# Small products between the k tiles of dense units 9 to 12, and three reorderings around the attention loop

**Trace summary.** One profiled execution on the slowest core, in us unless ns is written; L12 is line 12 of the kernel. 1 busy time (PEld: TensorE's weight loads), 2 busy tenths in 40 slices (PEclk: granted clock), 3 DMA queues, 4 the chain that ended last, 5 costly groups with the idle time before them and its releaser, 6 DMA issues.

```text
span 2491.6 us, 38495 instructions
## 1 busy us (share of the span) xinstructions
PE 2393.4 (96%) x13778; PEld 1943.3 (78%) x13778; DVE 1047.7 (42%) x1788; ACT 958.4 (38%) x1272; POOL 1048.5 (42%) x756
## 2 busy tenths in 40 slices
PE   8999998889999999999999899999999998999997
PEld 6777777768788888788887677778888776888886
DVE  4356565455555532322211856763333344322212
ACT  3245532233566632444422322224444523444321
POOL 3221240025455455455555534443333355555554
PEclk9899999999999999999999999999999998999999
DMA  5111120013232233223233222221222132223232
GB/s 155 60 43 43 51 77 3 4 68 101 84 100 93 93 109 101 93 93 100 93 101 102 96 76 69 79 83 64 81 84 76 60 101 67 93 93 101 93 102 92
DMA packets 60729, 204.18 MB, mean 82 GB/s; under 512 B 10940, under 2 KB 11708, under 8 KB 60380
## 3 DMA queue, kind: packets, MB, share of 16 engines
q1 hardware_dynamic: 55152, 196.45, 23.8%
q10 hardware_dynamic: 5488, 6.44, 0.9%
HBM read 200.76 MB, written 2.10 MB: 81 GB/s over the span
## 4 chain that ended last, share of the span: by engine, by line
PE 87%; DVE 9%; issue 2%; ACT 2%; DMA 0%; POOL 0%; DVEq 0%; ACTq 0%; SPq 0%
PE psum L388 85%; DVE rope_t L2286 2%; DVE qk_st L2285 2%; DVE rope_t L2278 1%; DVE qk_st L2288 1%; PE psum L572 1%; DVE blocks L1686 1%; PE psum L995 0%; DVE o_acc L1811 0%; ACT w_hi L1134 0%; DVE inv L1972 0%; DVE rst L1638 0%; DVE tmp L2207 0%; ACT zm L1394 0%; PE psum L685 0%
## 5 line engine op out<-in xcount | busy, mean ns | idle before, releaser
L361 POOL TENSOR_TENSOR w_lo<-raw,w_hi 128x512 fp32r<-128x512 f32 x732 | 1018.0, 1412 | 1417.4 <-ACT w_hi L1134 1417.3
L388 PE MATMUL psum<-h_hi,w_hi 128*128 128x512 f32 x2192 | 886.4, 404 | 30.1 <-DVE h_lo L1650 18.0
L388 PE MATMUL psum<-h_lo,w_hi 128*128 128x512 f32 x2192 | 861.6, 393 | 0.0
L1134 ACT ACTIVATE w_hi<-raw 128x1024 fp32r<-128x1024 f32 x366 | 386.2, 1056 | 798.5 <-PE psum L388 779.7
L388 PE MATMUL psum<-h_hi,w_lo 128*128 128x512 f32 x2192 | 552.5, 390 | 0.0
L388 PEld LDWEIGHTS psum<-h_hi,w_hi 128*128 128x128 f32 x2192 | 416.4, 190 | 140.3 <-issue 40.5
L388 PEld LDWEIGHTS psum<-h_lo,w_hi 128*128 128x128 f32 x2192 | 416.3, 190 | 88.7 <-issue 7.0
L388 PEld LDWEIGHTS psum<-h_hi,w_lo 128*128 128x128 f32 x2192 | 411.9, 188 | 87.8 <-issue 1.4
L388 PE MATMUL psum<-hid_hi,w_hi 128*128 128x512 f32 x528 | 209.6, 397 | 0.0
L388 PE MATMUL psum<-hid_lo,w_hi 128*128 128x512 f32 x528 | 207.4, 393 | 0.0
L1622 DVE TENSOR_TENSOR tmp<-psum,rst 128x512 f32<-128x512 f32 x100 | 69.1, 691 | 319.1 <-PE psum L388 318.7
(11 more groups left out here) (397 smaller groups left out, 2506.8 us busy)
## 6 DMA issues: line engine op xcount, KB each, us to landing
raw<-in_w SPq DMA_DIRECT2D x366, 512.0 KB, 3.2
x<-in_x SPq DMA_DIRECT2D x4, 512.0 KB, 6.0
x<-in_x ACTq DMA_DIRECT2D x1, 2048.0 KB, 7.8
out_y<-x SPq DMA_DIRECT2D x8, 256.0 KB, 2.1
mask<-in_mask ACTq DMA_DIRECT2D x1, 1536.0 KB
tmp<-in_cmp_w ACTq DMA_DIRECT2D x2, 512.0 KB, 5.9
masks<-in_masks ACTq DMA_DIRECT2D x1, 768.0 KB, 4.6
lora<-in_lora ACTq DMA_DIRECT2D x1, 512.0 KB, 4.3
```

Source lines behind the costliest of these rows:

```text
L361: pool.tensor_tensor(w_lo[:, g.slot, part], raw[:, g.slot, part], w_hi[:, g.slot, part].bitcast(F32), ALU.subtract).then_inc(sem("lo_ready ...
L388: return pe.matmul(out, lhsT, rhs, start=start, stop=stop)
L1134: act.activation(w_hi[:, g.slot], raw[:, g.slot], ACT.Copy).then_inc(sem("hi_ready"), 1)
```

**Old kernel.**

| what | before |
|---|---|
| time, median of 3 runs | 2498.26 us (2497.04 to 2499.57) |
| the profiled execution's own time | 2493.66 us |
| its span in the profile | 2491.6 us |
| TensorE matmul busy | 2393.4 us (96%) |
| VectorE, ScalarE, GpSimd busy | 42%, 38%, 42% |
| chain that ended last, by engine | TensorE 87%, VectorE 9%, ScalarE 2% |
| mean granted clock of TensorE | 0.985 |
| `lora<-in_lora`, from issue to landing | 4.3 us |

**Computes.**

```python
h = _rms_norm(x, norm_mix[l])
u = h @ w_in[l]
q, kc, vc, ks, vs, kw, vw, nsa_gl, rw, merge = _split(u, IN_SPLITS)
# NSA: q, k_slc and k_win are RMS-normed per head of 64
blocks = z.reshape(B, S, G, Dh)[:, tok] + pe[None, None, :, None, :]      # compress(z, pe, w1, w2)
hid = jax.nn.silu(jnp.einsum('bnlgd,lde->bnge', blocks, w1))
return jnp.einsum('bnge,ef->bgnf', hid, w2)
...
o = gb[..., 0:1] * o_cmp + gb[..., 1:2] * o_slc + gb[..., 2:3] * o_win     # three softmax attentions
# RWKV-7
z = z + mu * (z_prev - z)                                                  # token shift ("mix")
w = -jax.nn.softplus(-(w0 + jnp.tanh(wd) @ w_up).astype(f32)) - 0.5        # low-rank ("lora") products
a = jax.nn.sigmoid((a0 + ad @ a_up).astype(f32)); g = jax.nn.sigmoid(gd) @ g_up
```

**Modification.**

1. The compression's products, the query and key head sums and the key spread are no longer blocks: a function `beside(k)` puts an eighth of them behind each k tile's two high matmuls of units 9, 10, 11 and 12. Unit 8 runs ahead of the compression.
2. ScalarE and VectorE do their parts of the front in an order that fits this.
3. In the loop, `scale_part(t - 1)` stands ahead of `nsa_exp(t + 1)`, and `mix_previous(t - 1)` ahead of `nsa_max(t + 1)`.
4. Dense unit 16 of the merge part runs ahead of `nsa_back(15)`, in bank 0, in place of after it.

```diff
             def unit(g, o, hi, lo, ready=None, ks=range(8), start=0, stop=7, beside=None):
...
                     mm_hi(psum[:, o.slot], g.slot, k, hi[:, k], lo[:, k], k == start)
+                    if beside:
+                        beside(k)
...
-            for c in range(1, 8):
+            for c in range(1, 9):
                 nsa_unit(c)
-            (compression block) nsa_unit(8) (query sums block) nsa_unit(9)
+            def compress_rows(k):
+                if k == 0:
+                    pe.wait_ge(sem("cmp_in"), 64)
+                    pe.wait_ge(sem("blocks_ready"), 1)
+                for l in (2 * k, 2 * k + 1):
+                    for c in range(2):
+                        last = mm(hidden[half(c)], cmp_w1[:, c, l], row_pairs[:, c, l], l == 0, l == 15)
+                if k == 7:
+                    last.then_inc(sem("cmp_mm"), 1)
+            def query_sums(k):
+                if k == 0:
+                    pe.wait_ge(sem("head_squared"), 1)
+                n = k // 2
+                for b in (2 * (k % 2), 2 * (k % 2) + 1):
+                    last = mm(p2[:, 8 * n + 2 * b:8 * n + 2 * b + 2], sq_nsa[n][:, tok(b)], sel[:, 0:2])
...
+            nsa_unit(9, compress_rows)
+            nsa_unit(10, query_sums)
             pe.wait_ge(sem("cmp_act"), 1)
             (second compression products, 4 of 31 or 64 columns)
-            (key sums block) nsa_unit(10)
+            nsa_unit(11, key_sums)
             pe.wait_ge(sem("cmp_act"), 2)
             mm(p6[:, 64:64 + NC], blk64[:], k_cmp[:, 1, 0:NC]).then_inc(sem("cmp_mm"), 1)
-            nsa_unit(11)
             (transposes)
-            nsa_unit(12)
-            (key spread block)
+            nsa_unit(12, key_spread)
...
                 loop_part(t, 1)
                 nsa_pv(t)
+            loop_last = Index(A_UNITS + 16)
+            open_unit(loop_last)
+            pe.wait_ge(sem(f"freed{(loop_last + -1).slot}"), (loop_last + -1).half() + 1)
+            (24 matmuls of unit 16 into p0)
             nsa_back(15)
             pe.wait_ge(sem("nsa_out"), 16)
-            merge_unit(16)
             pe.wait_ge(sem("lora_in"), 16)
             pe.wait_ge(sem("rank_ready"), 1)
             lora_up(0)
 ScalarE
                 slc_copy(t, 1)
+                if 1 <= t <= R_TILES:
+                    scale_part(t - 1)
                 if t < 15:
                     nsa_exp(t + 1)
                 if t % 4 != 1:
                     high_part(loop_unit(t, unit_ended(t)) + 2)
-                if 1 <= t <= R_TILES:
-                    scale_part(t - 1)
 VectorE
                 win_copy(t, 1)
+                if 1 <= t <= R_TILES:
+                    mix_previous(t - 1)
                 if t < 15:
                     nsa_max(t + 1)
                 if t % 4 in (0, 3):
                     take_loop(t)
                 nsa_mix(t)
-                if 1 <= t <= R_TILES:
-                    mix_previous(t - 1)
```

More of the change, by code:

```diff
@@ L409, in open_bank, with unit @@
                     pe.wait_ge(sem(f"freed{o.slot}"), o.half())
-            def unit(g, o, hi, lo, ready=None, ks=range(8), start=0, stop=7):
+            def unit(g, o, hi, lo, ready=None, ks=range(8), start=0, stop=7, beside=None):
                 if ks[0] == 0:
@@ L473, in _, with nsa_unit, key_sums @@
             pe.wait_ge(sem("const_in"), 48)
-            def nsa_unit(c):
-                unit(Index(c), Index(c), h_hi, h_lo)
-            for c in range(1, 8):
+            def nsa_unit(c, beside=None):
+                unit(Index(c), Index(c), h_hi, h_lo, beside=beside)
+            for c in range(1, 9):
                 nsa_unit(c)
[L480 to L489, removed]
-                    last = mm(p2[:, 8 * n + 2 * b:8 * n + 2 * b + 2], sq_nsa[n][:, tok(b)], sel[:, 0:2])
-            last.then_inc(sem("head_sum"), 1)
-            nsa_unit(9)
+            def compress_rows(k):
[12 more added lines that the diff above has]
+                for b in (2 * (k % 2), 2 * (k % 2) + 1):
+                    last = mm(p2[:, 8 * n + 2 * b:8 * n + 2 * b + 2], sq_nsa[n][:, tok(b)], sel[:, 0:2])
+                if k == 7:
+                    last.then_inc(sem("head_sum"), 1)
+            def key_sums(k):
+                if k == 0:
+                    pe.wait_ge(sem("key_squared"), 1)
+                n, b = k // 4, k % 4
+                last = mm(p7[:, 8 * n + 2 * b:8 * n + 2 * b + 2], sq_nsa[4 + n][:, tok(b)], sel[:, 0:2])
+                if k == 7:
+                    last.then_inc(sem("key_sum"), 1)
+            nsa_unit(9, compress_rows)
+            nsa_unit(10, query_sums)
             pe.wait_ge(sem("cmp_act"), 1)
@@ L520, in _, with key_spread @@
             last.then_inc(sem("nsa_tm"), 1)
-            nsa_unit(12)
[L523 to L527, removed]
+            def key_spread(k):
+                if k == 0:
+                    pe.wait_ge(sem("key_rstd"), 1)
+                if k == 4:
+                    pe.wait_ge(sem("cmp_act"), 3)
+                n, bank, b = k // 4, (p5, p6)[k // 4], k % 4
+                for h in range(2):
+                    c = 32 + 8 * n + 2 * b + h
+                    last = mm(bank[half(h), tok(b)], rq[:, c:c + 1].to_broadcast([128, 64]), ident[:])
+                if k == 7:
+                    last.then_inc(sem("head_spread"), 1)
+            nsa_unit(12, key_spread)
             pe.wait_ge(sem("cmp_keys"), 3)
@@ L630, in _ @@
                 nsa_pv(t)
+            loop_last = Index(A_UNITS + 16)
+            open_unit(loop_last)
+            pe.wait_ge(sem(f"freed{(loop_last + -1).slot}"), (loop_last + -1).half() + 1)
+            for k in range(8):
+                mm_hi(p0, loop_last.slot, k, h_hi[:, k], h_lo[:, k], k == 0)
+            for k in range(8):
+                if k % 4 == 0:
+                    open_low(loop_last, k // 4)
+                last = mm_lo(p0, loop_last.slot, k, h_hi[:, k], k == 7)
+            last.then_inc(sem("unit_used"), 1)
             nsa_back(15)
@@ L1190, in _ @@
             square_u(4, 6)
+            high_part(Index(10))
+            square_u(5, 8).then_inc(sem("key_squared"), 1)
             act.wait_ge(sem("cmp_mm"), 1)
@@ L1197, in _ @@
             last.then_inc(sem("cmp_act"), 1)
-            high_part(Index(10))
-            square_u(5, 8).then_inc(sem("key_squared"), 1)
+            high_part(Index(11))
             act.wait_ge(sem("head_sum"), 1)
             act.activation(rq[:, 0:32], p2[:, 0:32], ACT.Sqrt, bias=eps, scale=1.0 / DH).then_inc(sem("head_root"), 1)
-            high_part(Index(11))
             act.wait_ge(sem("cmp_keys"), 1)
             act.activation(k_cmp[:, 1, 0:NC], k_cmp[:, 0, 0:NC], ACT.Square).then_inc(sem("cmp_act"), 1)
+            high_part(Index(12))
             act.wait_ge(sem("key_sum"), 1)
             act.activation(rq[:, 32:48], p7[:, 0:16], ACT.Sqrt, bias=eps, scale=1.0 / DH).then_inc(sem("key_root"), 1)
-            high_part(Index(12))
             act.wait_ge(sem("cmp_mm"), 3)
@@ L1695, in _ @@
             take_u(8)
+            take_u(9)
             dve.wait_ge(sem("head_root"), 1)
@@ L1700, in _ @@
             dve.tensor_scalar(q_neg[:], rq[:, 0:32], -(DH ** -0.5), None, ALU.mult).then_inc(sem("soft_step"), 1)
-            take_u(9)
+            take_u(10)
             dve.wait_ge(sem("gain_ready"), 2)
@@ L1710, in _ @@
             dve.memset(s_cmp5[:, :, :, :, NC:NC + 1], 0.0)
-            take_u(10)
+            take_zm(0)
             dve.wait_ge(sem("cmp_act"), 3)
@@ L1716, in _ @@
                                      ALU.mult, ALU.mult).then_inc(sem("cmp_keys"), 1)
-            take_zm(0)
             dve.wait_ge(sem("nsa_tm"), 1)
@@ L1860, in take_merge @@
                 take(w, w, zm[:, c, 1:])
+            loop_last = Index(A_UNITS + 16)
+            dve.wait_ge(sem("unit_used"), loop_last.value(1))
+            dve.tensor_tensor(zm[:, 16, 1:], p0, rst[:], ALU.mult).then_inc(sem(f"freed{loop_last.slot}"), 1)
             dve.wait_ge(sem("mixed"), R_TILES)
@@ L1878, in _ @@
             dve.wait_ge(sem("prep"), 3)
-            take_merge(16)
             gate_take(0)
```

**Predicted.** TensorE was taken to bound the kernel where the change acts; -4.4 (row-pair wait) - 4.1 (clock) - 3.4 (loop) + 1.3 (loop end) = -10.6 us, giving 2487.7 us, range 2483.5 to 2493.0.

**Effect.** New time over old: 0.9973, so close to no change.

| | before | after |
|---|---|---|
| time, median of 20 runs | 2497.83 us (2494.96 to 2506.0) | 2491.1 us (2484.79 to 2497.64) |
| ratio | | 0.9973, 95% interval 0.9964 to 0.9982 |
| the profiled execution's own time | 2493.66 us | 2488.51 us |
| its span | 2491.6 us | 2486.7 us |

The account below looks back on a forecast made before the run.

Parts of the forecast that it names:

- Wait for the compression's row pairs: Front: unit 8, moved ahead of the compression, outlasts TensorE's 4.4 us wait for VectorE's row pairs: -4.4 us.
- Full clock behind the small products: Front, dense units: small products spread between k tiles, dense work keeps full clock: -0.7 - 2.0 - 1.4 = -4.1 us.
- the small products keep their own cost between the k tiles: Front: spread small products cost what they did in blocks, weight loads staying exposed in equal number; no extra time charged.
- Loop: Attention loop: token-shift mix moved ahead of the maxima, so TensorE's eight waits for the window copies go: -3.4 us.
- Loop end: Unit 16 fills a 1.5 us wait but delays the lora load: +0.8 us, slow clock about 0.5 more: +1.3 us.
- The strongest way to slower: Units 9 to 12: 96 diluted dense matmuls at half clock, +19 us, 2507 us; chance of slower by over 0.2%: 0.03.

**Why the prediction was right in direction and too high in size.**

The kernel became 6.7 us faster (2497.83 to 2491.1 us), where 10.6 us were forecast. Main cause of the outcome: two gains, ahead of and inside the attention loop, and a loss behind it. By ratios to the kernel before, the front's part alone took 5.7 us off (2.7 to 8.7), the loop's part alone 6.2 us (2.5 to 9.7); both without the moved unit 16 took 13.5 us off (2483.14 us, ratio 0.9946, 9.5 to 17.7 us); with unit 16 moved ahead of the last transpose, only 6.7 us (4.5 to 9.0). In the traces the moved unit costs 4.3 us between the loop's last product and the first spread behind unit 19.

The time fell into the predicted range in part by luck. In traces the filled wait (7.0 us for 5.1 forecast) and the loop (5.7 for 3.4) brought more than forecast, and spreading the small products (no gain for 3.4) and the loop's end (4.3 us lost for 1.3) brought less; the misses partly cancel.

- **Wait for the compression's row pairs, forecast -4.4 us: right mechanism, too small.** With unit 8 in front, the wait is gone from the trace, and with it the slow clock behind it. Behind the wait the compression had run at half clock, 3.6 us to unit 8, and unit 8 took 6.4 us at 0.86. With the wait filled and the compression still in one block, they took 2.0 and 5.5 us at 1.00. From the last matmuls of unit 7 to the end of unit 8 and the compression it is 9.4 us in place of 16.4, so 7.0 us; the forecast had 5.1 for it, the 4.4 and the 0.7 of unit 8's clock.
- **Full clock behind the small products, forecast -4.1 us, 3.4 of them by the spreading: the clock came, this gain did not.** The changed kernel's units 8 to 12 ran at a granted clock of 1.00. The failed step is the sentence that the small products keep their own cost between the k tiles. With the same products in blocks, and the rest of the change kept, the compressed scores start at 106.57 us against 107.05, and the times cannot be told apart (ratios 0.9969 and 0.9973). Against that trace, spreading gained 4.7 us around the head sums, by the clock, and lost 5.4 us around compression and key spread. Of the 4.7 us, 3.1 are chance: with the front as before and only the loop reordered, the 32 query sums in a block and unit 9 behind them ran at 1.00 and took 9.15 us, where spread they take 9.2. The loss is there each time. Compression and key spread have weights of 64 columns: on each step from dense work to them and back the weight load is held until the matmul before it is nearly through. The first product comes about 0.1 us late, the dense matmul behind the products too, and so does the one after that, 0.33 us for each of the eight k tiles. With the key spread alone back in a block, the scores started 2.7 us earlier. The Trainium skill, page "TensorEngine Tiling (Array Packing)", section "Key Properties", says that changing the tiling mode drains TensorE. The trace agrees, if weights of 64 columns count as another mode than 128: the load of 64-column weights started 0.32 us after the start of the dense matmul ahead (97.41 and 97.09 us), that of a head sum, whose weights have the dense shape, 0.01 us after it (78.14 and 78.13 us). Narrow moving data is not the reason: products of 2 and of 31 columns with 128-column weights followed the dense matmul ahead after 0.23 us. The spreading itself thus brought no measurable gain; what the front gained came from the order of units and the filled wait.
- **Loop, forecast -3.4 us: right mechanism, too small.** The eight waits for the window copy vanished, but each had cost more than its idle time. Where TensorE had waited 0.56 us, the transposes behind the wait started 0.82 us after the one ahead; in the same step without the wait, 0.15 us after it:

```profile
270.54 0.27 PE L592 MATMUL psum<-ident,o_acc 128*128 128x128 f32 x1
271.36 0.85 PE L572 MATMUL psum<-ident,tmp 128*128 128x128 f32 x6 [0.56 <-DVE blocks L1797]
```

```profile
256.56 0.27 PE L614 MATMUL psum<-ident,o_acc 128*128 128x128 f32 x1
256.71 0.85 PE L594 MATMUL psum<-ident,tmp 128*128 128x128 f32 x6
```

That is 0.67 us for 0.56 of idle; the shorter kind of wait cost 0.46 us for 0.3. Four times each, they make 4.5 of the 5.7 us measured. Another 1.0 us lay at the same place in six steps that show no wait: there these transposes had started 0.39 to 0.42 us (three steps) and 0.17 us (three) after the one ahead, and now 0.11 us.
- **Loop end, forecast +1.3 us: much too small.** From the loop's last product to the first spread behind unit 19 the changed kernel takes 45.0 us, the one with unit 16 put back 40.6, the one before 39.0. The prediction saw that moving unit 16 delays the transpose and uncovers the lora load; TensorE did idle 3.3 us for it. The first lora product nevertheless started 0.5 us sooner, counted from the loop's last product, as the load took 3.2 us to land in place of 4.3. Missed was the clock. The prediction charged 0.5 us for it; in the changed kernel the lora products, the head sums and unit 17 ran at a granted clock of 0.60, 0.50 and 0.72 (1.00 is the 2.4 GHz level, 0.50 the 1.2 GHz level, a value between them a mean of both). Head sums took 6.83 us in place of 3.63, the lora products 3.3 in place of 2.0. With the load issued early, so that TensorE idled 0.4 and 0.8 us only, the head sums took 3.73 us. Unit 17's slow stretch cannot be put down to the wait: it ran at full clock only in the kernel before, and at 0.65 to 0.77 in all seven others, with the wait or without.

The time from the loop's last `v_win` product to the first spread behind unit 19, in eight traces:

| loop end | kernels | us |
|---|---|---|
| unit 16 behind the transpose | before; front alone; loop alone; front and loop | 39.0, 40.6, 42.3, 40.6 |
| unit 16 ahead, load late | changed; in blocks; key spread in a block | 45.0, 45.0, 46.2 |
| unit 16 ahead, load early | lora load and ranks ahead of the copy | 38.2 |

All three kernels that waited for the load show 6.83 us of head sums; the five others 3.6 to 4.8 us. That the wait brings the slow stretch is shown; that it alone does is not, since narrow work follows each time.

- **From 340 us on nothing was forecast to change.** 4.3 us of the 9.2 us ahead at 317 us are missing at the end of the profiled run. There the clock was down for some us at places where it was not before: 0.83 against 1.00 in the stretch that holds 640 us, 0.89 against 1.00 in the one that holds 1707 us. That this comes with the change was not shown: the kernels with the front's part alone and with the loop's part alone ran at a lower clock in both stretches too, and the one with both parts and unit 16 put back ran at 1.00 in both. The 20 times of the changed kernel spread over 12.9 us, with 2485.3 and 2486.1 us at a mean clock of 0.987 and 2497.4 and 2497.6 us at 0.980. The Trainium skill, page "TensorE: Matmul & The Clock Gate", Part 1, calls the number of slow matmuls at a kernel's start run-variable. The traces here agree: unit 1, the same in all, started between 23.87 and 25.38 us, by how long the half clock of unit 0 lasted.

The strongest way to slower, half clock over the diluted units, did not occur: no granted clock under 1.00 was seen there in any of the five kernels that spread these products through units 9 to 11.

**What to carry to other kernels.**

Price a filler by what it uncovers: before moving dense work ahead of a short producer, list the loads and activations that are issued behind that producer, and issue them first. Spread small matmuls between large ones only if their weights have the same shape as the large ones'; keep the others in a block. Price a wait by what runs slow behind it too: filling 4.4 us of idle time gave 7.0 us here. With clock drops of this size, judge a change of under 0.5% by the start of the same instruction in both traces and by many runs, never by one span.

**What the runs showed of the hardware that was not expected.**

- Continuously busy TensorE can still fall to half clock: in the kernel with blocks, the 32 two-column sums and unit 10 ran at 0.72 with no idle time between them. It does not each time: the same block and the dense unit behind it ran at 1.00 in one of the three traces that have them so.
- The same unchanged front took 114.29 us to the compressed scores in one run and 109.31 us in another, at a granted clock of 0.83 and 0.92 over the stretch from the compression on; 0.9 of the 5 us were there before it, from the half clock at the kernel's start. A single trace can mislead by 5 us there.
- 3.3 us without matmuls ahead of narrow work was followed by 10 us of work at a clock of 0.50 to 0.60, and full clock came back only within the dense unit behind it. Three of three traces with such a wait showed 6.83 us for the 32 head sums; with 1.2 us without matmuls in the same place, the 32 head sums ran at full clock.
